# A hybrid decoder step on one core: the last delta-rule turn in an order of its own, gate rows with eight places, and beta made by an exponential

### Which function is being tuned?

```python
z = h @ w_in                                   # q, k, v, gate (1024 columns each), b_raw, a_raw (8 each)
qkv, new_conv = _short_conv(qkv, conv_hist, w_conv)          # 4 taps, then silu
beta = jax.nn.sigmoid(b_raw)
g = -jnp.exp(a_log) * jax.nn.softplus(a_raw + dt_bias)
# per head, over chunks of a sequence:
v_new = ui - wi @ s
o = qd @ s + ai @ v_new
s = s * gl[..., None, None] + jnp.einsum('bhck,bhcv->bhkv', kd, v_new)
# then:
o = o * lax.rsqrt(jnp.mean(o * o, axis=-1, keepdims=True) + RMS_EPS) * norm_w
o = o.reshape(b, t, GDN_VW) * jax.nn.silu(gate)
y = o @ w_out
```

### What does the change do?

The preparation and turn 0 become one sequence on each engine. The conv history is turned behind the first sixth of product q. Beta is exp(-softplus(-x)): the b rows go through the same sign, `abs`, exponential and logarithm as the a rows, on 104 partitions, and `rows` gets a last exponential on ACT (`beta`); reciprocal, `beta1`, `dt`, `nega` and `exp_b` are gone. DVE scales q ahead of the decay and puts its taps between; v's product follows k's with the turned rows inside it. Turn 8 does 29 gate sixths; the splits of gates 2 to 5 and some gate steps stand later on DVE and ACT. Turn 9 is written out on PE, ACT, DVE and SP. Gate rows have eight places (the later four in `chist`, `sqg` and `rqk`), and `gate_raw_on` doesn't wait for `gate_lo`. The last head's `on` multiplies by the gate first and by the root factor after. The outputs' low-by-high pass goes last; `s_new` of head 7 follows the first two output additions. SP loads the weights of gate 6 and 7, and of four output blocks, earlier relative to the state's transfers. `s_last`, `r_last` and `v_last` are the steps of the chain as before. The core of the diff (indentation cut):

```diff
-return zc[:, h % 4, CONV - 1:] if h % 4 < 2 else y[:, h % 4 - 2]
+if h < 4:
+    return zc[:, h, CONV - 1:] if h < 2 else y[:, h - 2]
+if h == 4:
+    return chist[:].rearrange("p t b i -> p (t b i)")[:, 0:T]
+return sqg[:, h - 5] if h < 7 else rqk[:, 1]
...
-last_turn(GH, gates[2:3], gates[3:4], gates[4:6])
-last_turn(GH + 1, gates[6:8], outs[0:1], outs[1:2])
-with sp.Fori(1, KD // 2) as i:
+tail_turn(GH, gates[2:3], gates[3:4], gates[4:7])
+load(*gates[7][:1], 1, gates[7][1])
+sp.wait_ge(s_stored, 16 * (GH - 1))
+sp.dma_start(s_in[:], a["state_gdn"][0].rearrange("b h k v -> h k b v")[GH - 1]).then_inc(s_read, 16)
+for n, src in outs:
+    load(n, n % 2, src)
+sp.wait_ge(b_dve.sem, b_dve.at(f"s{QB - 1}", GH - 1))
+sp.dma_start(o["gdn_prompt"][0, 0][GH - 1], state[:]).then_inc(st_stored, 16)
+load(N_OUT_C + 2, 0, out_c[2])
+load(N_OUT_C + 3, 1, out_c[3])
+sp.wait_ge(b_dve.sem, b_dve.at("s_new", GH - 1))
+sp.dma_start(o["gdn_sample"][0].rearrange("b h k v -> h k b v")[GH - 1], s_in[:]).then_inc(s_stored, 16)
+with sp.Fori(2, KD // 2) as i:
...
+    if j == 0:
+        pe.wait_ge(crow_in, 16)
...
+                tr = nc.tensor.transpose(aux[:, 2 + half, t * 24:(t + 1) * 24], crow[0:24, tile * P:(tile + 1) * P], ident[0:24, 0:24])
+            R.done(f"chist{half}", tr)
...
+    if part == 1:
+        pe.wait_ge(acc_read, N_IN_C + 1)
+        G.done("tail_q", nc.tensor.transpose(acc[0:11, 0, TH:TH + P], zc[:, 0, SEQ:CONV - 1 + T], ident))
 R.done("ab", mm)
-pe.wait_ge(rstd_made, 3)
-pe.wait_ge(crow_in, 16)
-for half in range(2):
...
+pe.wait_ge(gg["dve"].sem, gg["dve"].at("z_q"))
+for j in range(6):
+    product_sixth(N_IN_C + 2, 0, j)
+    if j == 1:
+        pe.wait_ge(pre["dve"].sem, pre["dve"].at("cum"))
+        pe.wait_ge(pre["act"].sem, pre["act"].at("beta"))
+        for c in range(QB):
+            tr = nc.tensor.transpose(aux[:, 2, c * 72:(c + 1) * 72], rows[0:72, c * P:(c + 1) * P], ident[0:72, 0:72])
+        R.done("rows_turned", tr)
+    if j == 3:
+        pe.wait_ge(acc_read, N_IN_C + 2)
+        G.done("tail_k", nc.tensor.transpose(acc[0:11, 2, TH:TH + P], zc[:, 1, SEQ:CONV - 1 + T], ident))
...
     if part == 0:
+        pe.wait_ge(gate_hi, heads[-1] + 1)
+    if part == 1:
         pe.wait_ge(gate_lo, heads[-1] + 1)
...
+TAIL_SIXTHS = [1] * 13 + [2, 1, 2] + [1] * 3 + [2, 2, 2, 2, 0]
...
+    pe.wait_ge(ga["dve"].sem, ga["dve"].all(GH))
+    pe.wait_ge(ga["act"].sem, ga["act"].all(GH))
+    pe.wait_ge(gb["dve"].sem, gb["dve"].at("s_new", hb - 1))
+    chunk_v(0)
+    gates_on(2)
+    tail_sum(hb - 1, auxv(0))
+    chunk_o(0)
+    gates_on(2)
+    chunk_k(1)
+    gates_on(2)
+    chunk_v(1)
+    gates_on(2)
+    chunk_o(1)
+    gates_on(2)
+    chunk_k(2)
+    gates_on(2)
+    chunk_v(2)
+    gates_on(2)
+    chunk_o(2)
+    samples(0, 4)
+    gates_on(2)
+    chunk_k(3)
+    gates_on(48 - gate_sixths[0])
+    samples(4, NS - 1)
+    chunk_v(3)
+    outs_on(2)
+    chunk_o(3)
+    samples(NS - 1, NS)
+    outs_on(3)
+    wait(gb["dve"], f"s{QB - 1}")
+    tail_sum(hb, aux[:, 2:4, P:P + TH])
+    wait(gb["dve"], "do")
+    B.done("dv_turned", nc.tensor.transpose(aux[0:72, 0, 2 * P:3 * P], kv_cols[:, 1, 0:72], ident))
+    outs_on(4)
+
+last_turn()
 for m in range(2):
-    for part in range(3):
+    if m:
+        outs_on(12 - out_pieces[0])
+        gb_outer()
+    for part in (0, 2, 1):
         last = out_third(m, part, [GH - 1])
     last.then_inc(acc_full, 1)
...
-act.wait_ge(pre_dve.sem, pre_dve.at("ab"))
-R.done("exp_b", nc.scalar.activation(abt[0:40, 0], ab[0:40], ACT.Exp, scale=-1.0))
+convert(N_IN_C + 2, 0, N_IN_C // 2 + 1)
+G, A, B = gg["act"], ga["act"], gb["act"]
+act.wait_ge(acc_read, N_IN_C + 1)
+G.done("tap_q", nc.scalar.activation(y[:, 0], zc[:, 0, CONV - 1:], ACT.Copy, scale=column(wconv[:, CONV - 1], 0)))
+act.wait_ge(acol_in, 64)
+R.done("exp_a", nc.scalar.activation(acol[64:104, 3:4], acol[64:104, 0:1], ACT.Exp))
 act.wait_ge(pre_dve.sem, pre_dve.at("abs"))
-R.done("exp_sp", nc.scalar.activation(abt[64:104, 1], abt[64:104, 1], ACT.Exp))
+R.done("exp_sp", nc.scalar.activation(abt[0:104, 1], abt[0:104, 1], ACT.Exp))
 act.wait_ge(R.sem, R.at("exp_sp"))
-R.done("ln_sp", nc.scalar.activation(abt[64:104, 1], abt[64:104, 1], ACT.Ln, bias=one_col[64:104]))
-R.done("exp_a", nc.scalar.activation(acol[64:104, 2:3], acol[64:104, 0:1], ACT.Exp))
-
-G, A, B = gg["act"], ga["act"], gb["act"]
+R.done("ln_sp", nc.scalar.activation(abt[0:104, 1], abt[0:104, 1], ACT.Ln, bias=one_col[0:104]))
+act.wait_ge(pre_dve.sem, pre_dve.at("sp"))
+act.wait_ge(pre["pool"].sem, pre["pool"].at("rows_zero"))
+R.done("beta", nc.scalar.activation(rows[0:40], abt[0:40, 2], ACT.Exp, scale=-1.0))
+nc.scalar.preload_act_table_set("silu_and_others")
...
+act.wait_ge(gg["dve"].sem, gg["dve"].at("tap_q3"))
+G.done("silu_q", nc.scalar.activation(y[:, 0], y[:, 0], ACT.Silu))
+convert(N_IN_C + 3, 1, N_IN_C // 2 + 1)
+act.wait_ge(gg["dve"].sem, gg["dve"].at("tap_k3"))
+G.done("silu_k", nc.scalar.activation(y[:, 1], y[:, 1], ACT.Silu))
+nc.scalar.preload_act_table_set("natural_log_exp_and_others")
...
+v_last(0)
+nc.scalar.preload_act_table_set("natural_log_exp_and_others")
+act.wait_ge(gt["dve"].sem, gt["dve"].at("on", GH - 3))
+tail_factor(GH - 2, auxv(0))
+nc.scalar.preload_act_table_set("silu_and_others")
+convert(N_GATE + 6, 0, N_GATE // 2 + 3)
+gate_hi_on(1)
+v_last(1)
+gate_silu_on(4)
+gate_hi_on(2)
+gate_hi_on(3)
+convert(N_GATE + 7, 1, N_GATE // 2 + 3)
+v_last(2)
+gate_silu_on(5)
+gate_hi_on(4)
+convert(N_OUT_C, 0, N_OUT_C // 2)
+gate_hi_on(5)
+gate_silu_on(6)
+v_last(3)
+gate_hi_on(6)
+gate_silu_on(7)
+nc.scalar.preload_act_table_set("natural_log_exp_and_others")
+act.wait_ge(gb["pe"].sem, gb["pe"].at(f"o{QB - 1}", GH - 1))
+B.done("oT", nc.scalar.activation(yo[:, 1, 0:SEQ], aux[:, 3], ACT.Copy))
+tail_sq(GH - 1, 1)
+convert(N_OUT_C + 1, 1, N_OUT_C // 2)
+tail_factor(GH - 1, aux[:, 2:4, P:P + TH])
 gate_hi_on(7)
...
+dve.wait_ge(rstd_made, 3)
+own(ppool, "zc")
+scaled(zc[:, 0, CONV - 1:], N_IN_C, 0)
+convert(N_IN_C + 2, 0)
...
+own(ppe, "ab")
+R.done("ab", nc.vector.tensor_tensor(halves(ab), aux[:, 2:4, 0:TH], halves(rstd), ALU.mult))
...
+R.done("signed", nc.vector.tensor_scalar(abt[0:104, 0], ab[0:104], acol[0:104, 2:3], acol[0:104, 1:2], ALU.mult, ALU.add))
...
+R.done("abs", nc.vector.scalar_tensor_tensor(abt[0:104, 1], abt[0:104, 0], -1.0, abt[0:104, 0], ALU.mult, ALU.min))
+taps("q", 0, (0, 1))
...
+R.done("g", nc.vector.tensor_scalar(abt[64:104, 0], abt[64:104, 2], acol[64:104, 3:4], -1.0, ALU.mult, ALU.mult))
...
+R.done("cum", nc.vector.tensor_tensor_scan(rows[64:104], delta[64:104, G_KEEP:G_KEEP + T], abt[64:104, 0], 0.0, ALU.mult, ALU.add))
+own(pact, "beta")
+own(R, "cum")
 R.done("rows_hi", nc.vector.tensor_copy(rows_r[:], rows[:]))
...
+scaled(zc[:, 1, CONV - 1:], N_IN_C + 1, 1)
+taps("q", 0, (2,))
+sample_tap("q", 0)
...
+taps("k", 1, (0, 1, 2))
+sample_tap("k", 1)
...
 def gate_raw_on(h):
-    if h >= 4:
-        dve.wait_ge(gate_lo, h - 3)
     dve.wait_ge(acc_full, N_GATE + h + 1)
...
     if tail:
         gate_raw_on(1)
-        convert(n0 + 3, 1)
+        convert(n0 + 2, par)
...
+    if tail:
+        convert(n0 + 3, 1)
     level(5)
     if tail:
         gate_raw_on(2)
...
     if tail:
-        convert(n0 + 5, 1)
-        gate_raw_on(3)
+        convert(n0 + 4, 0)
+        gate_og_on(0)
...
-    if c_on and a_on:
+    if c_on:
         tail_on(hc, 1 - par)
+    if tail:
+        gate_og_on(1)
+        convert(n0 + 5, 1)
...
+gate_lo_on(0)
+gate_og_on(2)
+s_last(0)
+gate_raw_on(4)
+r_last(1)
+gate_og_on(3)
+gate_lo_on(1)
+tail_on(GH - 2, 0)
+convert(N_GATE + 6, 0)
+s_last(1)
+gate_lo_on(2)
+r_last(2)
+gate_og_on(4)
+gate_lo_on(3)
+gate_raw_on(5)
+convert(N_GATE + 7, 1)
+s_last(2)
+gate_lo_on(4)
+r_last(3)
+gate_og_on(5)
+gate_raw_on(6)
+convert(N_OUT_C, 0)
+gate_lo_on(5)
+gate_og_on(6)
+gate_raw_on(7)
+s_last(3)
...
+gate_lo_on(6)
+own(B, "do", GH - 1)
+own(gb["act"], "oT", GH - 1)
+dve.wait_ge(gate_silu, GH)
+gt["dve"].done("on", nc.vector.scalar_tensor_tensor(gateT[:, GH - 1], yo[:, 1], params[:, 44:45], gate_rows(GH - 1), ALU.mult, ALU.mult))
+convert(N_OUT_C + 1, 1)
+own(gb["pe"], "dv_turned", GH - 1)
...
+own(gt["dve"], "on", GH - 1)
+own(gt["act"], "o_rs", GH - 1)
+nc.vector.tensor_tensor(gate_rows(GH - 1), gateT[:, GH - 1], ors, ALU.mult).then_inc(gate_og, 1)
 gate_lo_on(7)
...
 out(0)
+new_samples()
...
+R.done("sign_b", nc.gpsimd.memset(acol[0:64, 2:3], -1.0))
+pool.wait_ge(R.sem, R.at("sign_b"))
+R.done("sign_a", nc.gpsimd.memset(acol[64:128, 2:3], 1.0))
```

More of the change, by code:

```diff
@@ L647, in turn, with tail_turn @@
                     sp.dma_start(gdn_sample, s_in[:]).then_inc(s_stored, 16)
-            def last_turn(it, first, second, third):
+            def tail_turn(it, first, second, third):
                 gdn_prompt = o["gdn_prompt"][0, 0][it - 2]
@@ L1207, in turn @@
                     wait(gb["dve"], "s_new", hc)
-                if c_on and not a_on:
-                    tail_sum(hc, auxv(0))
```

(18 more changed lines are left out.)

235 lines of the change are left out of this document (110 added, 125 removed).

### What did one profiled run look like?

How to read it: one execution, slowest core, us unless ns; L and a number is a source line. 1 busy time by engine, 2 the same in 40 slices (tenths; PEclk the granted TensorE clock), 3 DMA queues, 4 the chain that set the end, 5 groups by cost and what they waited for, 6 DMA issues and landing times.

```text
span 1571.5 us, 29619 instructions
## 1 busy us (share of the span) xinstructions
PE 1471.7 (94%) x11476; PEld 1418.7 (90%) x11476; DVE 820.4 (52%) x1326; ACT 576.6 (37%) x1001; POOL 199.8 (13%) x190
## 2 busy tenths in 40 slices
PE   6998999999999999978999989997799999999997
PEld 5996779999999999978988888897799999999997
DVE  5575434444344344567777777755354433443443
ACT  4223213322222222437666666644233222221234
POOL 5600001200000000212332222220120000000002
PEclk8999889999999999989999999988799999999999
DMA  6552112653454332212122222212223333233322
GB/s 183 130 147 64 45 59 81 199 199 119 147 174 164 96 87 87 76 40 67 43 57 70 70 70 55 69 43 68 65 86 92 93 94 90 84 94 93 93 72 90
DMA packets 241366, 147.52 MB, mean 94 GB/s; under 512 B 5884, under 2 KB 238865, under 8 KB 240868
## 3 DMA queue, kind: packets, MB, share of 16 engines
q1 hardware_dynamic: 239376, 140.61, 30.9%
q0 software_dynamic: 1584, 5.70, 1.1%
q10 hardware_dynamic: 332, 0.24, 0.1%
HBM read 137.35 MB, written 26.36 MB: 104 GB/s over the span
## 4 chain that ended last, share of the span: by engine, by line
PE 82%; DVE 11%; issue 3%; ACT 3%; DMA 1%; ACTq 0%; DVEq 0%; SPq 0%
PE acc L719 56%; PE acc L1018 8%; PE aux L899 1%; PE aux L1154 1%; DVE y L2087 1%; PE acc L851 1%; PE aux L1126 1%; PE aux L1163 1%; PE aux L927 1%; PE acc L1062 1%; DVE w_lo L1747 1%; PE aux L1131 1%; DVE gmat L2102 1%; PE aux L1190 1%; PE aux L1156 1%
## 5 line engine op out<-in xcount | busy, mean ns | idle before, releaser
L1747 DVE TENSOR_TENSOR w_lo<-w_raw,w_hi 128x1024 fp32r<-128x1024 f32 x200 | 259.1, 1296 | 143.1 <-ACT w_hi L1360 136.5
L1360 ACT ACTIVATE w_hi<-w_raw 128x1024 fp32r<-128x1024 f32 x200 | 209.7, 1049 | 216.5 <-PE acc L719 181.8
L719 PE MATMUL acc<-h_hi,w_hi 128*128 128x260 f32 x1600 | 211.9, 284 | 4.6 <-ACT h_hi L1372 3.7
L719 PE MATMUL acc<-h_lo,w_hi 128*128 128x260 f32 x1600 | 210.3, 284 | 0.7 <-DVE h_lo L1754 0.7
L719 PE MATMUL acc<-h_hi,w_lo 128*128 128x260 f32 x1600 | 209.2, 283 | 0.0
L719 PEld LDWEIGHTS acc<-h_hi,w_hi 128*128 128x128 f32 x1600 | 199.8, 189 | 6.6 <-ACT h_hi L1372 5.0
L719 PEld LDWEIGHTS acc<-h_lo,w_hi 128*128 128x128 f32 x1600 | 200.1, 190 | 1.5 <-DVE h_lo L1754 1.5
L719 PEld LDWEIGHTS acc<-h_hi,w_lo 128*128 128x128 f32 x1600 | 199.8, 190 | 0.0
L2348 POOL TENSOR_TENSOR ssum<-ssum,sq 128x520 f32<-128x520 f32 x40 | 56.3, 1408 | 841.8 <-issue 721.7
L719 PE MATMUL acc<-g_hi,w_hi 128*128 128x260 f32 x912 | 124.3, 288 | 7.3 <-ACT g_hi L1399 5.1
L719 PEld LDWEIGHTS acc<-g_hi,w_hi 128*128 128x128 f32 x912 | 116.6, 193 | 9.7 <-ACT g_hi L1399 6.3
(11 more groups left out here) (354 smaller groups left out, 2033.9 us busy)
## 6 DMA issues: line engine op xcount, KB each, us to landing
...
```

The source lines that it names most:

```text
L719: last = nc.tensor.matmul(acc[:, 2 * slot + b, 0:TH], w[:, slot, k * P:(k + 1) * P], x[:, k, b * TH:(b + 1) * TH], start=part == 0 and k == 0,
L1360: nc.scalar.activation(w_hi[:, slot], w_raw[:, slot], ACT.Copy).then_inc(w_hi_made, 1)
L1747: nc.vector.tensor_tensor(w_lo[:, slot], w_raw[:, slot], w_hi[:, slot].bitcast(F32), ALU.subtract).then_inc(w_lo_made, 1)
```

### How fast was the old version?

| | us |
|---|---|
| median of 3 runs | 1558.97 (1555.85 to 1564.26) |
| the profiled execution | 1573.27 |
| its span, first to last instruction | 1571.5 |
| PE busy in the span | 1471.7 |
| DVE, ACT, POOL busy | 820.4, 576.6, 199.8 |

### Did it help?

Change in run time: -2.6%.

The changed kernel takes 1525.37 us (median of 4 runs, 1516.63 to 1532.79); the kernel before, run beside it, 1561.62 (1555.85 to 1570.27). The medians differ by 36 us. The ratio on record is 0.974, with a 95% interval of 0.969 to 0.979, which stands for 41 us (32 to 49). 43.9 were forecast. The profiled execution of after has a span of 1514.8 us at a mean granted clock of 0.982; that of before had 1571.5 at 0.957.

The account below looks back on a forecast made before the run. TensorE, busy 94%, bounds the kernel; only its gaps and half clock pay. Gains 10.5 + 35.7 + 2.4 = 48.6, less allowances 43.9, take 1573.27 to 1529.4 us; times 0.991, 1515 (1506 to 1532, 8 in 10).

Parts of the forecast that it names:

- Start: Preparation and turn 0: DVE and ACT set the slower path, gcb of turn 1 comes 10.5 us earlier (8.5 to 11.8).
- Turns 1 to 7 keep their order and only start earlier: Turns behind the new start: order unchanged, only an earlier start, no cost counted.
- Turn 8: Later gate 2 split removes a gap and the half clock behind it; first delta-rule matmul comes 13.9 us earlier.
- Turn 9: Delta-rule chain hidden beside gate sixths at full clock; 37.9 us from turn 8's end to the output product.
- the narrow places: Turn 9: update s1 (0.6 us spare), last low part just in time, next output product waiting 0.3; 1 us set against each.
- Behind it: Output product after turn 9: with no gap in front it runs at full clock, gaining 2.4 us.
- hidden by 6 us of matmuls per product there: Output products: new sample state, moved behind two stream additions, costs nothing; uncovered, about a split's length (1.23 us).
- The 4.7 us that I had set against the sum: Allowance: 1 us for each of three narrow places, 1.7 for one more half-clock piece; 48.6 became 43.9.
- Late steps: Rival, turn 9: half the steps still held behind gate work on DVE and ACT, costing 11 us, 1526; chance 0.18.
- Slower: Rival: interleaved pieces of turns 8 and 9 hold the clock at 1.2 GHz; 1571 at 85%; chance 0.02.
- The clock in spite of the filling: Rival, turns 8 and 9: clock stays low for 36% of 66 us PE work, costing 24 us, 1539; chance 0.04.
- Clock 1.00 from there through turns 8 and 9 but for a piece or two: Sign of being right: full PE clock from gcb of turn 1 through turns 8 and 9, nearly without half-clock pieces.

Follow-up runs that it names:

- recip: The changed kernel with beta made by a reciprocal on DVE again, behind the scan; its start takes 32.8 us instead of 29.3.
- split_late: The kernel before with DVE's weight splits of gates 2 to 5 each one place later in turn 8; 1563.43 us beside 1564.74, ratio 0.997.
- before_3: The kernel before, nothing edited, profiled a third time; start, turn 8 and turn 9 take 155.9 us together, against 164.1 in the first profile.
- four_places: The changed kernel with four places for gate rows again and the wait for gate_lo restored; turn 9 takes 39.24 us.
- late_loads: The changed kernel with SP loading the weights of gates 6 and 7 behind the samples' state transfers again; turn 9 takes 39.2 us.
- after_again: The changed kernel, nothing edited, profiled once more; 1528.63 us beside 1564.74 for the kernel before, ratio 0.9763.
- lo6_early: The changed kernel with gate 6's low part ahead of state update s3 on DVE; 1520.71 us beside 1566.66 for the kernel before, ratio 0.9719.

### Why was the prediction right, and where it was not?

The forecast was 1515 (1506 to 1532) and faster; 1525.4 was measured. The mechanism holds, and so do the lengths of the start, turn 8 and turn 9. The size is 8 us too large by the medians and 3 by the ratio, and three terms of the sum are wrong: turns 8 and 9 were priced from one execution, turn 1 was priced at nothing, and the gain behind the tail was lost to a wait. By its own steps:

*Start: 10.5 forecast, 11.1 measured* (709.22 - 668.83 = 40.4 before, 688.43 - 659.12 = 29.3 after). The three operations on 104 partitions take 0.55, 0.70 and 0.70, so to add nothing for them was the right choice. That DVE and ACT are the slower path is shown by recip, where 3.40 us more on DVE cost 3.4. The step that failed is "Turns 1 to 7 keep their order and only start earlier". The same working had PE done 1.3 us ahead of that path (11.8 against 10.5), and I let PE's wait there cost nothing more. It is the 1.90 us gap at 689.58, with 0.79 behind it, and in eight of nine executions a half-clock piece begins there. Turn 1 takes 37.2 to 39.6 us then, 36.7 on average with the old start. In the profiled execution of after no piece stands there (36.8 us), so the one pair of profiles doesn't show it.

*Turn 8: 13.9 forecast, 14.7 in the profiled pair* (63.99 to 49.32), but 11.6 and 10.0 against the other two executions of before. split_late shows that the gap belonged to the split; before_3 shows that the half clock behind it comes and goes.

*Turn 9: 37.9 us forecast, 39.2 measured*; the gain is 20.4 in the profiled pair and 16.9 against before_3. Of the narrow places, `s1` was ready in time: DVE had done the split at 1048.4 and waited 0.46 us for PE. The low part that was said to meet PE "just in time" came 0.62 late, through POOL's product, which my count of DVE's 22 us (24.1 in the trace) did not hold. Turns 8 and 9 together were forecast at 35.7 and win 35.1 in the pair, but that is the luck of an execution of before that was long there.

*Eight places and SP's order:* I gave them the removal of waits. four_places and late_loads show 39.2 us without the one or without the early loads of gates 6 and 7. That the orders on DVE, ACT and PE carry turn 9 follows by exclusion; no run undoes them one by one.

*Behind it: 2.4 forecast.* The output product did start at full clock (2.18 us for the first 16 matmuls, 3.84 before), but the stretch to the end took 437.3 us against 436.3. Over all executions it takes 434.9 to 437.5 with the new tail and 435.7 to 436.3 with the old. A gain of 2.4 is not in that. PE at the next two output blocks, before and after, and in after what the second waits for, on ACT, DVE and SP (SPq is SP's queue; its second row is four loads merged):

```profile
1143.18 2.08 PE L719 MATMUL acc<-g_hi,w_hi 128*128 128x260 f32 x16
...
1148.92 2.08 PE L719 MATMUL acc<-g_hi,w_hi 128*128 128x260 f32 x16
```

```profile
1083.39 2.08 PE L732 MATMUL acc<-g_hi,w_hi 128*128 128x260 f32 x16
...
1090.87 2.18 PE L732 MATMUL acc<-g_hi,w_hi 128*128 128x260 f32 x16 [1.58 <-ACT w_hi L1452]
```

```profile
1089.77 1.06 ACT L1452 ACTIVATE w_hi<-w_raw 128x1024 fp32r<-128x1024 f32 x1 [3.87 <-DMA w_raw<-in_w_out_c]
```

```profile
1081.20 1.21 DVE L2482 TENSOR_TENSOR s_in<-s_in,aux 128x1024 f32<-128x1024 f32 x1
```

```profile
1082.44 0.38 SPq L695 DMA_DIRECT2D out_gdn_sample<-s_in  x1
1083.20 14.19 SPq L547 DMA_DIRECT2D w_raw<-in_w_out_c  x4
```

The gain did come: the second of these products starts 5.85 us behind the first now and 8.01 before (1083.39 - 1077.54, 1143.18 - 1135.17), 2.2 us. One product later 0.4 is left of it. SP issues the weights of the fifth output block behind its wait for `s_new` (12.4 us) and the samples' store, and `s_new` was moved behind two additions to the stream; ACT waits 3.87 us for these weights and PE 1.58. In all nine executions with the new tail PE has this gap, 1.02 to 1.74 us, and in none with the old. The step that failed is "hidden by 6 us of matmuls per product there": it followed `s_new` on DVE and PE, and not the load that stands behind it in SP's queue. No run moves that load, so its price is read from the traces. Until 24 us before its end after is still 0.2 us ahead; in these last 24 it loses 1.2, beside half-clock pieces that begin some 4 us earlier than in before. What sets them there stays open.

*From the profile to the median: the step that was off most.* I scaled by 0.991, as if the profiled execution were long in everything. It was long in half-clock time, 134.5 us (109 on average over 23 runs, by span and mean clock), and part of that stood in the very stretches that the change removes. Averaged over the four executions with the old turns 8 and 9 these take 120.5 us, so the tail wins 31.9, where 35.7 were forecast. In terms of the sum of 48.6: 3.8 too much there, 2.4 that were lost behind it, 2.1 given back in turn 1 (38.8 against 36.7 on average), 0.6 too little at the start. That makes 41. The 4.7 us that I had set against the sum covered most of this, in part by luck: of the narrow places one took 0.62, the half-clock piece came in turn 1 and not in the tail, and the two larger terms were not among them. The ratios on record stand for 41 us, 37 in after_again and 44 in lo6_early, and 41 lies within all three intervals. The 36 us between the medians of the first two lie within the intervals of these two as well, so no further term can be read from the difference.

*The rivals.* Late steps: in turn 9 one gap of 0.62 us is all (the 1.58 behind it is a late load, not a late step). Slower: no. The clock in spite of the filling: not in turns 8 and 9, where it is 1.00 in all eight executions without an added gap of 4.76 us; but it is the right name for what happens in turn 1. Its price of 24 us took 36%, a share of the time, as a share of the work; as a share of the time it is 14.5 (66 / 0.82 = 80.5). "Clock 1.00 from there through turns 8 and 9 but for a piece or two" was wrong for turns 1 to 7, which hold 20 to 38 us at half with the new start and 24 to 27 with the old. The Trainium skill's rule on small idles between groups of matmuls (page "TensorE: Matmul & The Clock Gate", section "A second HAM failure mode: psum-queue depth-cycling"), which I weighed against the row of 1012 to 1034, fits those turns: PE waits 1.8 to 1.9 us for `gmat` once in each of them (1.81 at 720.77 and 1.89 at 894.74 in after_again), and half-clock pieces of 3.4 us begin at 721.2 and 895.3.
